# Differential attention and retention scores in blocks between the last three projections' matmuls

**Profile.** The page is one execution under the profiler, slowest core; times in us unless marked ns, Lnnn a source line. Parts: engine busy times, 40 slices in busy tenths (PEclk is TensorE's granted clock), DMA queues, the critical chain, the costliest instruction groups (busy, mean ns, idle before and its releaser), DMA issues.

```text
span 1511.9 us, 23795 instructions
## 1 busy us (share of the span) xinstructions
PE 1431.4 (95%) x9625; PEld 1280.0 (85%) x9625; DVE 866.9 (57%) x1368; ACT 573.6 (38%) x970; POOL 419.0 (28%) x296
## 2 busy tenths in 40 slices
PE   4999999999995999999999999999999769999998
PEld 2899999967763899999999999997776559999998
DVE  2566565558444575566666655555763438566652
ACT  3433334333332443344343433433433335434421
POOL 1133233305001132333423233341320103333432
PEclk8899999999986899999999999999998779999999
DMA  9877787632530287776557877672444007545651
GB/s 319 259 223 255 231 262 210 189 111 94 179 101 8 56 251 231 228 238 189 152 157 237 268 224 231 165 230 93 155 147 142 8 1 221 170 141 158 174 156 49
DMA packets 322653, 261.23 MB, mean 173 GB/s; under 512 B 8096, under 2 KB 288240, under 8 KB 322416
## 3 DMA queue, kind: packets, MB, share of 16 engines
q1 hardware_dynamic: 321152, 255.25, 55.1%
q0 software_dynamic: 1392, 4.46, 0.9%
HBM read 255.22 MB, written 4.46 MB: 172 GB/s over the span
## 4 chain that ended last, share of the span: by engine, by line
PE 92%; ACT 2%; DVE 2%; SPq 2%; issue 1%; DMA 1%; DVEq 0%; ACTq 0%; POOL 0%
PE ps L567 22%; PE ps L569 21%; PE ps L568 21%; PE ps L731 5%; PE ps L732 5%; PE ps L736 5%; PE ps L593 4%; PE ps L752 1%; PE ps L756 1%; SPq L472 1%; PE ps L691 1%; SPq L451 1%; ACT arena L1132 1%; PE ps L646 1%; PE ps L645 1%
## 5 line engine op out<-in xcount | busy, mean ns | idle before, releaser
L1223 DVE TENSOR_TENSOR w_lo<-raw,w_hi 128x1024 fp32r<-128x1024 f32 (+3 forms) x304 | 481.2, 1624 | 121.9 <-ACT w_hi L980 119.6
L980 ACT ACTIVATE w_hi<-raw 128x1024 fp32r<-128x1024 f32 (+1 forms) x304 | 324.2, 1114 | 281.4 <-PE ps L569 186.0
L567 PE MATMUL ps<-h_hi,w_hi 128*128 128x322 f32 x1344 | 423.2, 315 | 0.0
L569 PE MATMUL ps<-h_hi,w_lo 128*128 128x322 f32 x1344 | 417.6, 311 | 0.0
L568 PE MATMUL ps<-h_lo,w_hi 128*128 128x322 f32 x1344 | 416.6, 310 | 0.0
L1659 POOL TENSOR_TENSOR w_lo<-raw,w_hi 128x512 fp32r<-128x512 f32 (+1 forms) x112 | 209.3, 1869 | 641.0 <-ACT w_hi L980 641.0
L567 PEld LDWEIGHTS ps<-h_hi,w_hi 128*128 128x128 f32 x1344 | 253.2, 188 | 24.0 <-issue 24.0
L568 PEld LDWEIGHTS ps<-h_lo,w_hi 128*128 128x128 f32 x1344 | 254.3, 189 | 0.0
L569 PEld LDWEIGHTS ps<-h_hi,w_lo 128*128 128x128 f32 x1344 | 252.6, 188 | 0.0
L1045 ACT ACTIVATE t_buf<-t_buf,shift_w 128x256 f32<-128x256 f32 (+1 forms) x176 | 65.9, 421 | 414.4 <-DVE t_buf L1297 414.4
L567 PE MATMUL ps<-g_hi,w_hi 128*128 128x320 f32 x704 | 218.0, 310 | 0.0
(11 more groups left out here) (174 smaller groups left out, 1565.7 us busy)
## 6 DMA issues: line engine op xcount, KB each, us to landing
raw<-in_w_ff_up SPq DMA_DIRECT2D x176, 512.0 KB, 5.2
ada_raw<-in_w_ada SPq DMA_DIRECT2D x134, 512.0 KB, 6.8
raw<-in_w_ff_down SPq DMA_DIRECT2D x64, 704.0 KB, 6.2
raw<-in_w_in SPq DMA_DIRECT2D x48, 512.0 KB, 4.6
raw<-in_w_out SPq DMA_DIRECT2D x16, 512.0 KB, 5.6
first_raw<-in_w_ada SPq DMA_DIRECT2D x10, 512.0 KB, 8.0
out<-arena POOLq DMA_DIRECT2D x9, 256.0 KB, 4.7
arena<-in_cache_k SPq DMA_DIRECT2D x2, 1024.0 KB, 7.3
```

The source lines that it names most:

```text
L567: pe.matmul(out, hi, mhi, start=start, stop=False)
L569: return pe.matmul(out, lo, mhi, start=False, stop=stop)
L980: act.activation(w_hi[s % 2][:, hf * w:(hf + 1) * w], raw[s % 2][:, hf * w:(hf + 1) * w], ACT.Copy).then_inc(hi_ready, 1)
L1223: dve.tensor_tensor(w_lo[s % 2][:, cols], raw[s % 2][:, cols], w_hi[s % 2][:, cols], ALU.subtract)\
```

**Timings so far.**

| | us |
|---|---|
| median of 3 runs | 1513.92 (1511.34 to 1513.93) |
| the profiled execution's own time | 1513.69 |
| its span, first to last instruction | 1511.9 |
| TensorE busy | 1431.4 (95%) |
| VectorE busy | 866.9 (57%) |
| ScalarE busy | 573.6 (38%) |
| GpSimd busy | 419.0 (28%) |

**Computes.**

```
rq, rk, rv, rg, dq, dk, dv = split(h @ w_in)
rq, rk = rotary(rq), rotary(rk) * RET_DK ** -0.5
o_r, s_new = retention(rq, rk, rv, s0)        # decayed, causal scores; carried state
o_r = rms_norm(o_r) * silu(rg)
dq, dk = rotary(rms_norm(dq)), rotary(rms_norm(dk))
k_all, v_all = cached + new                    # sample only
s = (q . k) * Dh ** -0.5, masked by chunks of 64
p = softmax(s)[:, :, 0] - lam * softmax(s)[:, :, 1]
o_d = rms_norm(p @ v_all) * (1 - lambda_init)
x += gate1 * (concat(o_r, o_d) @ w_out)
```

**Change tried.** The column groups come in the order keys, queries, values, retention q and k, retention v, gate. The first two use banks 0 to 2 and 3 to 5 as before; the last four all use banks 0 to 2, so each waits, tile by tile, until ScalarE has copied the group before out. That leaves banks 3 to 7 from step 6 on for the attention: 3 and 4 for scores, 5 for transposes, 6 and 7 for results. A function called before every quarter, `attention_at`, puts the units' pieces between the blocks of steps 6 to 11, and the retention's scores, in two pairs of heads, at quarters 44 and 47:

```diff
+            def attention_at(l, q):
+                if q == 2:
+                    select(FFN_GROUPS[l, 0][-1])
+                if q in TURN_AT:
+                    turn_nth(l, TURN_AT.index(q))
+                if q in (28, 32, 36, 40, 45):
+                    turn_probs(l, (28, 32, 36, 40, 45).index(q))
+                if q in (24, 28, 32, 36, 40):
+                    scores(l, (q - 24) // 4)
+                if q == 32:
+                    own_scores(l, 2)
+                if q in (29, 33, 37, 41, 46):
+                    weigh(l, (29, 33, 37, 41, 46).index(q))
+                if q == 37:
+                    own_scores(l, 3)
+                if q in (44, 47):
+                    ret_scores(l, (q - 44) // 3)
...
+TURN_AT = [10, 12, 14, 16, 17, 18, 19, 22, 24, 26, 38, 39, 42]
+MIX_ORDER = [(1, 1), (2, 1), (0, 1), (0, 0), (1, 0), (2, 0)]
...
-        UNITS = ((1, (0, 1)), (1, (2, 3)), (0, (0, 1, 2, 3)), (2, (0, 1)), (2, (2, 3)))
+        UNITS = ((1, (0, 1)), (1, (2, 3)), (2, (0, 1)), (2, (2, 3)), (0, (0, 1, 2, 3)))
...
                 for i in range(IN):
+                    in_step(l, i, lambda q: attention_at(l, q))
+                wait_apart(pe, diff_out, l * 3 + 2)
+                for m in range(2):
+                    mix_turn(l, m)
                 retention(l)
...
+                wait_apart(pe, diff_out, l * 3 + 3)
+                mix_turn(l, 2)
                 wait_apart(pe, mix_lo, l * 6 + 3)
...
                 out_half(l, 0, 1)
                 out_half(l, 1, 1)
+                wait_apart(pe, ret_out, l * 3 + 3)
+                for m in range(3, 6):
+                    mix_turn(l, m)
+                wait_apart(pe, mix_lo, l * 6 + 6)
+                out_half(l, 0, 0)
+                out_half(l, 1, 0)
+                wait_apart(pe, state_copied, l + 1)
                 for i in range(2, OUT):
                     banks(l, S_OUT + i, 0)
-                    for hf in range(2):
+                    for hf in (1, 0):
                         out_half(l, i, hf)
```

The calls on ScalarE and VectorE are put in a matching order, with the splits of the projection's weights between the units' pieces. The prompt's mask is no longer added by matmuls, but by VectorE in PSUM (`hidden` is the part of the scores that the mask hides):

```diff
                     if qt < 2:
+                        hidden = ps[0:CHUNK, bank:bank + 2, :].rearrange("p c (h k) -> p c h k", k=keys)[:, :, :, keys - CHUNK:]
+                        dve.tensor_scalar(hidden, hidden, NEG, None, ALU.add)
+                        dve.drain()
```

More of the change, by code:

```diff
@@ L682, in ffn, with turn @@
                     wait_apart(pe, mod_taken, FFN_GROUPS[l, f][-1] + 1)
-            def turn(l, n, src, rows, parts=P, blocks=4, bank=None):
+            def turn(l, n, src, rows):
                 if n >= 2:
-                    wait_apart(pe, turn_copied, l * 16 + n - 1)
+                    wait_apart(pe, turn_copied, l * TURNS + (n - 1 if n < 10 else n))
                 if n == 1:
                     wait_apart(pe, mod_taken, FFN_GROUPS[l, 0][-1] + 1)
-                for b in range(blocks):
-                    mm = pe.transpose(ps[0:parts, 6 + n % 2, b * P:b * P + rows], src[0:rows, b * parts:(b + 1) * parts],
+                for b in range(4):
+                    mm = pe.transpose(ps[:, turn_bank(n), b * P:b * P + rows], src[0:rows, b * P:(b + 1) * P],
                                       ident[0:rows, 0:rows])
@@ L860, in mix_turn @@
+                for h in range(HEADS):
+                    a, hv, hd = h // 2, slice(h * DV, (h + 1) * DV), slice(h * DH, (h + 1) * DH)
+                    rows = slice(h % 2 * DH, h % 2 * DH + DH)
+                    mm = pe.matmul(ps[rows, 3, 256 + a * DV:256 + (a + 1) * DV], k_dec[0:DEC, 2, hd], rv_nat[0:DEC, 2, hv],
+                                   start=True, stop=True)
+                mm.then_inc(state_done, 1)
             def mix_turn(l, m):
                 t, half = MIX_ORDER[m]
-                for b in range(4 if m < 5 else 2):
-                    if m < 5:
+                for b in range(4 if (t, half) != (2, 1) else 2):
+                    if (t, half) != (2, 1):
@@ L1126, in exps @@
                     act.wait_ge(max_ready, l * NU + n + 1)
[L1127 removed]
+                    bank, keys = SCORE_BANK, unit_keys(n)
                     for c in range(2):
@@ new lines, in _ @@
+                act.activation(table_probe[:], eps_col[:], ACT.Exp)
+                copy_turned(l, 7)
+                copy_out(5, v_nat, copied)
+                copy_turned(l, 8)
+                split(l, S_IN + 7)
+                exps(0)
+                copy_turned(l, 9)
+                copy_probs(0)
+                split(l, S_IN + 8)
+                exps(1)
+                copy_out(7, rqk_raw, rqk_copied)
+                copy_probs(1)
+                split(l, S_IN + 9)
+                exps(2)
@@ new lines, in _ @@
+                diff_square(0)
+                copy_probs(2)
+                split(l, S_IN + 10)
+                copy_turned(l, 10)
+                copy_turned(l, 11)
+                exps(3)
+                copy_out(9, rv_nat, copied)
+                copy_probs(3)
+                split(l, S_IN + 11)
+                diff_square(1)
+                copy_turned(l, 12)
+                exps(4)
+                split(l, S_OUT)
+                copy_probs(4)
+                diff_square(2)
+                act.activation(table_probe[:], eps_col[:], ACT.Silu)
@@ L1186, in _ @@
+                copy_out(11, gate_nat, copied, ACT.Silu)
+                mix_head(0)
+                mix_head(1)
+                ret_square(0)
+                ret_square(1)
+                mix_head(2)
+                ret_square(2)
+                split(l, S_OUT + 1)
+                ready_sqrt()
+                for m in range(3, 6):
+                    mix_head(m)
                 for i in range(OUT):
@@ L1578, in combine @@
                     e = DIFF_TILES.index(qt)
-                    first = heads[0] if qt < 2 else n - 3
+                    first = heads[0] if qt < 2 else n - 2
                     dve.scalar_tensor_tensor(unit_e[:, e, first:first + nv], sums[:, 0:nv], DV * EPS, sums[:, 0:nv],
```

589 lines of the change are left out of this document (283 added, 306 removed).

**Predicted.** It took the units' serial chain, with its waits and half-clock time, as the bound. Per layer 78.0 + 31.8 + 0.8 + 7.6 + 1.4 = 119.6 us, 239.2 for two against 285.6: 1513.7 - 46.4 = 1467 us, range 1446 to 1490.

**Effect.** Run time went down by 4.1%.

The changed kernel takes 1451.66 us (median of 4 runs, 1448.18 to 1452.34), the kernel before 1512.63 (median of 4): a ratio of 0.9591, 95% interval 0.9576 to 0.9606. Forecast were 1467, in a range of 1446 to 1490: the time lies in it, but the gain is 62 us where I had 46. The profiled execution took 1451.63 us against 1513.69.

The account below looks back on a forecast made before the run.

Parts of the forecast that it names:

- the two waits: TensorE waits 2.0 us at quarter 37 (weighing of unit 2) and 2.3 us at quarter 40 (transposes of unit 3).
- the forecast case: The main forecast of 1467 us: chains hidden behind projection blocks, two waits left in the steps; chance 0.62, range 1456 to 1480.
- the rival of a clock that holds: TensorE's clock stays full through the waits, so 2 x 7.6 us less, 1452 us; chance 0.20.
- I give each of the two waits in steps 9 and 10 one such fall: Clock falls of 2.8 us each behind quarters 37 and 40: 5.6 us, with 2.0 in the tail 7.6 per layer.
- the 0.16 for a switch: Extra TensorE time for a 64-row turn over a full one; nine groups with 64 rows or columns, 1.4 us per layer.
- 0.74 a head: Price of the retention's prompt scores on TensorE, from 2.23 us for three heads; with sample parts 3.6 us.
- four pairs, 1.9: Price of unit 4's score matmuls on TensorE in steps 6 to 11: 1.9 us.
- 3.85 by its window: Price of the state's twelve matmuls after step 11, part of the retention's 9.9 us.
- 1.13: Price in us of TensorE's weighing for each of three prompt units in steps 6 to 11.
- 0.57: Price in us of each of five transposes of probabilities on TensorE in steps 6 to 11.
- The chains that don't fit: Slower handovers bring three short waits, two longer ones and three more falls: 18 us per layer, 1503 us; chance 0.13.
- Half clock all through the steps: TensorE at 1.2 GHz throughout steps 6 to 11: 57 us more per layer, 1581 us, slower than before; chance 0.03.

Follow-up runs that it names:

- the filled run: Changed kernel plus nine TensorE matmuls with unused results in the wait at quarter 37, before unit 2's weighing: 1447.31 us, ratio 0.9568 to the kernel before.
- the first experiment: Changed kernel with unit 1's scaling moved ahead of step 10's split on VectorE: 1443.83 us, ratio 0.9545 to the kernel before.
- the last experiment: Changed kernel with scaling before split, unit 3's exponentials before the copies, reordered tail, and retention's first matmuls waiting only for the gate's first tile: 1424.34 us.

**Why the prediction was right, and where its sizes were off.**

The mechanism held, except for the clock: the pieces hide between the blocks, the two waits stand where they were forecast, and undoing the interleave gives all of the gain back. Falls and pieces were both priced too high, so the time lies below the forecast case's own 1456 to 1480, and inside the wider range because that reached down to the rival of a clock that holds. The times of the two layers' stretches, term by term (work is what is left without waits and falls; the falls are priced against the filled run's 4.19 us, those of the tail by layer 0's twelve output matmuls at half, and the state's matmuls and transposes of layer 1 beside layer 0's):

| both layers, us | forecast | measured |
|---|---|---|
| work in steps 6 to 11, with the switches | 150.2 | 141.8 |
| waits in steps 6 to 11 | 8.6 | 9.2 |
| work in the tail | 54.6 | 50.0 |
| waits in the tail | 9.0 | 10.6 |
| output halves in order (1,0) | 1.6 | 1.5 |
| falls of the clock | 15.2 | 7.3 |
| sum | 239.2 | 220.4 |

- **The waits** were right: 2.0 and 2.3 forecast, 2.0 and 2.6 measured, released by the instructions named. In the tail the sum is near and the parts are not. I left out the copy of the gate out of the three banks, 1.19; the third mix tile took 1.50 (forecast 1.2), the last ones 1.61 (1.0), the split 0.25 and 1.78 (2.3). The 0.25 is in layer 0, where the half before it ran at half clock: the slower half filled the wait, as forecast.
- **The step that failed most is "I give each of the two waits in steps 9 and 10 one such fall"**: 15.2 us for falls where 7.3 came. There was one fall per layer in these steps and not two, and it cost 2.8 us in layer 0 but 1.5 in layer 1. The rows of before could not tell which wait brings a fall, and the runs don't either: the same wait of 2.6 us had one in the first experiment, in both layers, and none in the changed kernel and the filled run. The price was read from one case, too. The wait of 3.46 us that it came from the earlier trace rows stands at the start of each layer's projection; here are the 6.10 us behind it in layer 1, in the kernel before and in the last experiment:

```profile
1049.50:1055.60 6.10, 6.10 (x22) 4.41 (x22) 5.82 (x14) 2.00 (x6) 0.00 (x0) 0.72 0.01 3
1006.71:1012.81 6.10, 6.10 (x29) 4.62 (x30) 5.82 (x14) 2.00 (x6) 0.00 (x0) 1.00 0.00 0
```

With the earlier trace rows that makes a clock of 0.50, 0.72 and 1.00 behind the same wait: a fall of 2.8 us, one of some 1.6 (two blocks and the four small matmuls behind them take 6.2 us there and 4.6 in the last case), and none. The trace of before had the second already. What is shown is that idle time at quarter 37 brought the fall there, and that no fall is left in the steps without the two waits.

- **The prices of the pieces** were too high, by 8.4 us in the steps and 4.6 in the tail. Among them the 0.16 for a switch: from a block's last three matmuls it is 0.79 us to the start of a 64-row piece (448.43 to 449.22) and 0.70 to that of a full turn (421.84 to 422.54), so by these two rows a switch takes some 0.1. "0.74 a head" for the retention's scores came from heads that share one half of the rows; paired they take 1.12 us for two. Unit 4's "four pairs, 1.9" took 1.1, and the state's "3.85 by its window" 1.66. For all three the order of halves is at least part of the reason: exchanged, they take 2.2, 1.6 and 2.1 again. The rest of the state's difference wasn't tried. Two more prices were lengths that overlap what follows: the weighing of a prompt unit, "1.13", is followed by the next block 0.81 us after its start (446.15 to 446.96), and the transposes of probabilities, "0.57", by the next block after 0.35 (443.61 to 443.96), like any turn.
- **The rivals.** 1452 for a clock that holds is where the time came out, but for another reason: the clock fell, if half as much as forecast, and cheaper pieces did the rest. The chains that don't fit: no other unit waited for its chain. Half clock all through the steps: it was 0.96 and 0.98. My own range for the forecast case was too narrow on the fast side: it had no bound for pieces below their row's price.

**What to carry to other kernels.**

Where a chain of small steps leaves TensorE waiting, put it between dense matmuls, and write one time line with each engine's calls in program order: it gave the two remaining waits to within 0.3 us, and each was then removed by exchanging two calls on ScalarE or VectorE. Price a small matmul from its start to the start of the next, and with its neighbours: the same six took 1.12 or 2.2 us by their order, and a mask of 64 columns 0.3. Count what falls of the clock cost as a range from nothing to the full price for each wait: the same 3.46 us brought a fall of 2.8 us, one of 1.6, or none.

**What was not expected of the hardware.**

- A mask matmul (identity by 64 columns) took 0.3 us at full clock, as long as a pair of unit 4's score matmuls with 128 columns each (1.16 for four pairs).
- Filling 2.0 us of waiting with matmuls made the kernel some 4 us faster, though the weighing behind it began no earlier.
- The same wait of 3.46 us was followed by a clock of 0.50, 0.72 or 1.00 over the next 6.10 us.
- Matmuls whose neighbours sit on the other half of the array's rows (and in the other bank) or columns ran in 0.5 to 0.8 of the time, but the four of 256 columns in a prompt unit took 1.14 us in either order.
